# Router stages of both mixture layers without filler products on constants

### Which function is being tuned?

```python
def hier_moe(h, p, l):
    ...
        lg = (t @ wg).astype(jnp.float32)
        gi = jnp.argmax(lg, axis=-1)
        gp = jnp.take_along_axis(jax.nn.softmax(lg, axis=-1), gi[:, None], axis=1)[:, 0]
        le = (t @ we).astype(jnp.float32).reshape(S, N_GROUPS, EXP_PER_GROUP)
        le = jnp.take_along_axis(le, gi[:, None, None], axis=1)[:, 0]
        tv, ti = lax.top_k(jax.nn.softmax(le, axis=-1), TOP_K)
        tw = tv / jnp.sum(tv, axis=-1, keepdims=True) * gp[:, None]
        eidx = gi[:, None] * EXP_PER_GROUP + ti
        cw = jnp.sum(jax.nn.one_hot(eidx, N_EXPERTS, dtype=jnp.float32) * tw[..., None], axis=1)
        gu = jnp.einsum('sd,edf->sef', t, w_gu)
        hid = jax.nn.silu(gu[..., :D_EXPERT]) * gu[..., D_EXPERT:] * cw[..., None].astype(t.dtype)
        return jnp.einsum('sef,efd->sd', hid, w_down)
```

### What was edited?

The six calls of the helper in the router are taken out, 11 filler products in layer 0 and 25 in layer 1. The two calls behind the mixture layers stay. A call of the helper also opened a bank, so the banks of the products behind it are numbered otherwise.

```diff
@@ -1071,7 +1071,6 @@
                 if l == 0:
                     for n in range(MSTEPS + 10, MSTEPS + 13):
                         late_step(n)
-                keep_busy(7 if l else 1)
                 eng.wait_ge(in_sems[f"router_in{l}"], 32)
                 pb = bank.open("logits", l)
@@ -1096,7 +1095,6 @@
                     for n in range(MSTEPS + 13, MSTEPS + 16):
                         late_step(n)
                     bank.held.clear()
-                keep_busy(9 if l else 3)
                 pe.wait("mask", l)
                 pb = bank.open("rank", l)
@@ -1106,10 +1104,8 @@
                 full(ins, "rank", l)
-                keep_busy(5 if l else 2)
                 if l == 0:
                     mod_turn(EARLY + 1)
-                    keep_busy(1)
                 for hf in range(2):
@@ -1127,7 +1123,6 @@
                                 if part == 1:
                                     full(ins, "rows", l, c, hf)
-                keep_busy(4)
                 pe.wait("passes", l)
```

### What did one profiled run look like?

One profiled execution on the slowest core, in us unless ns is written; L12 is line 12 of the kernel. 1 busy time (PEld: TensorE's weight loads), 2 busy tenths in 40 slices (PEclk: granted clock), 3 DMA queues, 4 the chain that ended last, 5 costly groups with the idle time before them and its releaser, 6 DMA issues.

```text
span 1153.1 us, 21524 instructions
## 1 busy us (share of the span) xinstructions
PE 1056.8 (92%) x8699; PEld 626.1 (54%) x8699; DVE 517.8 (45%) x1382; ACT 312.3 (27%) x599; POOL 21.6 (2%) x37
## 2 busy tenths in 40 slices
PE   5379999999988798899999999899898899999997
PEld 3036666678985454644444446556665644444445
DVE  2540429658545117444444436134337544444435
ACT  2112223132313004422222213133315322222212
POOL 2000000000000000000000000000000000000001
PEclk9689999999998898999999999999899999999998
DMA  8742240664225775499999999355725199999991
GB/s 227 255 146 74 73 146 1 230 221 149 75 78 216 301 305 238 187 421 402 421 422 422 422 365 367 103 215 207 292 110 217 59 423 398 419 421 422 422 387 46
DMA packets 55237, 297.15 MB, mean 258 GB/s; under 512 B 7028, under 2 KB 8408, under 8 KB 23672
## 3 DMA queue, kind: packets, MB, share of 16 engines
q1 hardware_dynamic: 53072, 290.18, 63.9%
q0 software_dynamic: 1888, 5.79, 2.1%
q10 hardware_dynamic: 200, 0.06, 0.0%
HBM read 293.77 MB, written 2.24 MB: 257 GB/s over the span
## 4 chain that ended last, share of the span: by engine, by line
PE 78%; DVE 10%; DMA 8%; ACT 2%; issue 1%; SPq 0%; ACTq 0%; POOL 0%; DVEq 0%; POOLq 0%
PE bank L1175 18%; PE bank L820 16%; PE bank L1200 9%; PE bank L944 9%; PE bank L1214 7%; DMA ring<-in_ada_w 4%; DVE work L1675 4%; PE bank L758 3%; PE bank L1125 2%; DMA ring<-in_moe_w_gu 2%; PE bank L956 2%; PE bank L809 2%; PE bank L1345 1%; DVE ring L1675 1%; PE bank L1297 1%
## 5 line engine op out<-in xcount | busy, mean ns | idle before, releaser
L820 PE MATMUL bank<-work,ring 128*128 128x320 f32 x768 | 219.9, 444 | 9.3 <-DMA ring<-in_rw_w_rkv 6.9
L1175 PE MATMUL bank<-ring,work 128*64 128x512 f32 x992 | 226.4, 594 | 0.7 <-DMA ring<-in_moe_w_gu 0.5
L820 PEld LDWEIGHTS bank<-work,ring 128*128 128x128 f32 x768 | 146.5, 194 | 84.1 <-issue 20.3
L1175 PEld LDWEIGHTS bank<-ring,work 128*64 128x64 f32 x992 | 72.2, 137 | 128.8 <-issue 127.5
L1200 PE MATMUL bank<-ring,work 128*64 128x512 f32 x496 | 119.5, 598 | 0.0
L1405 ACT ACTIVATE work<-bank 128x320 f32<-128x320 f32 (+6 forms) x120 | 59.6, 533 | 204.9 <-PE bank L944 49.3
L2052 DVE SCALAR_TENSOR_TENSOR work<-work,small,bank 128x256 f32<-128x256 f32 x32 | 21.8, 681 | 182.5 <-ACT work L1577 99.6
L1214 PEld LDWEIGHTS bank<-parts_rounded 128*128 128x128 f32 x512 | 75.2, 188 | 15.1 <-issue 11.4
L1214 PE MATMUL bank<-parts_rounded 128*128 128x320 f32 x512 | 81.5, 315 | 0.1
L2071 DVE SCALAR_TENSOR_TENSOR x_res<-bank,mod,x_res 128x256 f32<-128x256 f32 (+1 forms) x256 | 75.9, 378 | 0.0
L2064 DVE TENSOR_TENSOR parts_rounded<-bank,parts_rounded 128x512 fp32r<-128x512 f32 x64 | 44.1, 689 | 53.5 <-ACT parts_rounded L1588 53.5
(11 more groups left out here) (248 smaller groups left out, 1218.2 us busy)
## 6 DMA issues: line engine op xcount, KB each, us to landing
ring<-in_moe_w_gu SPq DMA_DIRECT2D x124, 1024.0 KB, 12.0
ring<-in_moe_w_down SPq DMA_DIRECT2D x62, 1024.0 KB, 13.1
ring<-in_ada_w SPq DMA_DIRECT2D x32, 1024.0 KB, 5.1
ring<-in_rw_w_rkv SPq DMA_DIRECT2D x6, 2048.0 KB, 8.1
ring<-in_ada_w SPq DMA_DIRECT2D x4, 2048.0 KB, 29.2
work<-in_kv_ada_w SPq DMA_DIRECT2D x8, 1024.0 KB, 7.9
work<-in_ada_w SPq DMA_DIRECT2D x8, 1024.0 KB, 8.2
ring<-in_rw_w_o SPq DMA_DIRECT2D x2, 2048.0 KB, 11.8
```

The source lines that it names most:

```text
L820: ins = mm(pb[:, 0:T], w512(s)[:, c, 128 * (m % 4):128 * (m % 4) + 128], src[:, c, :], c == 0, c == C - 1)
L1175: ins = mm(ps[3 + 4 * u][64 * v:64 * v + 64, :], xe[:, u, c, 64 * v:64 * v + 64], gu_of(2 * u + v, c, by_fifth), c == 0, c == C - 1)
```

### How fast was the old version?

| What | Value |
|---|---|
| Time, median of 3 runs | 1157.29 us (1154.18 to 1161.92) |
| Time of the profiled execution | 1154.9 us |
| Its span | 1153.1 us |
| Mean granted TensorE clock | 0.97 of full |
| TensorE busy | 1056.8 us (92% of the span) |
| VectorE busy | 517.8 us (45%) |
| ScalarE busy | 312.3 us (27%) |
| Filler matmuls, all of the kernel | 102 records; 430/432/902 ns min/median/max |
| Granted clock, 440 to 445 us (logits, layer 0) | 0.69 |
| Granted clock, 455 to 460 us (before rows, layer 0) | 0.67 |
| Granted clock, 866 to 930 us (router, layer 1) | 1.00 in every stretch looked at |

### What happened to the run time?

Slower: a run takes 0.84% more time than it did.

Without the fillers of the two router stages the kernel takes 1169.27 us (median of 18 runs) against 1158.6 us before (18 runs). The ratio is 1.0084, with a 95% interval of 1.0067 to 1.0102: about 9.7 us slower (7.8 to 11.8 us; the two medians lie 10.7 us apart). The profiled execution has a span of 1167.8 us, at a mean granted clock of 0.951 against 0.970 before.

A forecast was written before the change was run, and what follows sets the result against it. VectorE and ScalarE were taken to set the pace in the router stages. Terms 1.8 + 0.7 + 3.4 + 0.3 - 0.5 = 5.7 us, less about 0.7 hidden, gave 5 us slower: 1162 us, range 1155 to 1171.

The forecast's parts named there:

- this mechanism: Router stages: without fillers TensorE idles, its granted clock falls, costing 1.1 to 2.0 us per idle stretch ahead of large products.
- First expert products of both layers: Start of the expert loop, now following over 2.7 us without work: 1.7 us lost in each layer.
- The price: Cost per idle stretch: 1.1 us from layer 0's logits, 2.0 us from sixteen products after the starting weight wait.
- Logits of layer 1: Router of layer 1: logit products behind a stretch that becomes idle lose 1.8 us.
- Sorted rows of layer 1: Router of layer 1: rows lose only 0.7 us, since their second parts wait for VectorE anyway.
- Rows of layer 0: Sorted rows in layer 0's router: removing the 2.50 us filler on the chain of waits gains 0.5 us.
- Logits of layer 0: Router of layer 0, where only one filler stands ahead of the logits: they lose 0.3 us more.
- Less 0.7 us hidden behind the last weight transfers: End of the sum: the last weight transfers hide about 0.7 us of the 5.7 us loss.
- The strongest way to the other side: Layer 0's rows do not wait for VectorE, the filler's whole 2.5 us returns, the clock stays up: about 1154 us.

### Why was the prediction right, and what it mis-sized?

The main cause of the 9.7 us by which the kernel got slower is TensorE's granted clock. The fillers ran while TensorE waited for VectorE and ScalarE. Without them TensorE idles there, its clock falls to half, and the logits, sorted rows and first expert products behind run partly at that level. In layer 1 of the changed kernel the clock was 0.50 in the windows from 924 to 930 us, and the first 32 expert products took 9.46 us instead of 7.09; the time that they ran at half speed accounts for all of that. With only the four fillers ahead of them put back they took 7.09 us again. With the fillers' bank openings kept and only their products left out, the kernel stayed at 1169.52 us, so the other numbering of the banks is not the cause.

The prediction had this mechanism, and 1162 us in a range of 1155 to 1171 us, slower by less than 1%; 1169.27 us and a ratio of 1.0084 (1.0067 to 1.0102) came out. Its sum was 5 us, about half of the loss; that the time still fell inside the range is owed to the range's width. The places of the sum, and the projection that it left out, lost 10.9 us in the changed kernel's profile, and most terms were too small:

- First expert products of both layers: 1.7 us each was said. The changed kernel's profile shows 2.5 and 2.4 us. The price had been taken from two other places that lost 1.1 and 2.0 us (the logits of layer 0 and the first large products of the kernel). In layer 1 the same 2.4 us came again with the bank openings kept. In layer 0 that kernel, which runs the same products, lost only the 1.7 us that were said, so 2.5 us there may be one execution's.
- Logits of layer 1: 1.8 us was said, 1.3 us came.
- Sorted rows of layer 1: 0.7 us was said, since VectorE holds back their second parts; 1.4 us came. The rows ran at half clock for about 5 us, longer than that wait hid.
- Rows of layer 0: a gain of 0.5 us was said, for the filler that stood on the chain of waits. They do start 2.0 us sooner after the rank, and take 2.9 us longer at the lower clock: a loss of 0.9 us. With the three fillers ahead of these rows alone taken out of the kernel before, that place lost 0.3 us, and 0.4 us in a second profile. This step had the wrong sign: the filler on the chain paid for itself. Before, the half clock fell mostly on the filler, whose four matmul records took 2.50 us; after, it fell on the rows, and windows of 0.50 reach to 469 us, nearly six microseconds into them.
- Logits of layer 0: 0.3 us was said. The profile of after shows 1.3 us, but a kernel with the same products and no filler took 6.32 us for them, less than the 6.44 us of before. Nothing is shown there.
- Less 0.7 us hidden behind the last weight transfers: nothing was hidden. TensorE's waits for those weights came to 0.5 us before and 0.6 us after.
- Left out of the sum: the key-value projection behind layer 0, which took 19.15 us instead of 17.46 though its own fillers stayed. From its start to the mean square of layer 1, 1.1 us of that was left.

The last point, and part of the first, come from one place. Taking only the three fillers ahead of the rows of layer 0 out of the kernel before gave ratios of 1.0038 (1.0017 to 1.0059) and 1.0026 (1.0002 to 1.005), 3.0 to 4.4 us, of which the rows themselves explain 0.3 to 0.4. The rest is 1.7 us at layer 0's expert products and 1.7 us at the projection, in both profiles of that kernel; in both profiles of the kernel before neither place was slow. So the loss moves on to places whose fillers nobody touched. How it does so was not isolated. What the traces show is that the fillers, the waits around them and the products are the same there, that the rows ahead of the expert products had run longer and more of them at half clock, and that the clock fell about one microsecond after the expert products had begun, and within a microsecond after the projection had.

The strongest way to the other side that was weighed was about 1154 us, with the whole 2.5 us of the filler in layer 0 regained and the clock kept. It failed on both counts: the rows started only 2.0 us sooner and ended later, and the clock fell.

The Trainium skill, "TensorE: Matmul & The Clock Gate", section "HAM oscillation — how this bites in real kernels", tells of products that wait for transfers between bursts and then start at the low clock burst after burst. By that the trace agrees, with waits for VectorE and ScalarE in place of transfers: each router stage has three such bursts, and in layer 1 of the changed kernel all three started at 0.50 and lost 1.3 to 2.4 us each.

### What carries over to other kernels?

Where TensorE waits for other engines ahead of dense products, work on constants that ends inside the wait need not cost anything: in layer 1 of this kernel it moved no step on the chain of waits, and it was worth 1.3 to 2.4 us for each wait. Look for windows of half clock that reach into the products behind it. A filler that stands on the chain of waits may still pay, so weigh its length against how much longer the next products run at half clock. And count such a change over the whole trace: with fillers taken out at one place, two later places lost 1.7 us each with their own fillers in place.

### What did the runs show that was not expected?

- Four fillers, followed by idle times of 1.0 and 0.66 us, kept the clock at full in layer 0 of the kernel before (7.09 us for the expert products, in two profiles). The same four, followed by the same idle times, did not in the three profiles that had them but lacked the fillers ahead of the sorted rows of layer 0 (8.78 to 8.79 us). A filler's worth at one place is not its own alone.
- The clock can fall while TensorE is already dense: with only the four fillers ahead of the expert loop put back into the changed kernel, TensorE was in layer 0 busy 0.83 of the window from 483 to 484 us and 1.00 of the next, and in that next one the granted clock went below full, behind two windows that were 0.22 and 0.23 busy.
- Products on all-ones and other constants do hold the clock up: in layer 1 of the kernel before, every stretch looked at from 866 to 930 us was at 1.00, and without them the clock fell to 0.50 three times in the same stage.
